# Gathering the first quad of experts by a transposition with a permutation matrix

## The chip, the cores and the metric

The kernel runs on one core of one Trainium2 chip. The metric is the device time of one execution in microseconds (us), as a median of several runs. All times in the text are microseconds unless they are marked ns. The engines are TensorE (PE; its weight loads, PEld, overlap its matmuls), VectorE (DVE), ScalarE (ACT), GpSimd (POOL) and SyncE (SP), whose queue starts the weight DMAs.

## What is computed

A decoder trunk of four layers on 256 tokens of width 1024. Each layer has a token mixer (short convolution, retention, spatial gating MLP, convolution again), a layer norm, a mixture-of-experts FFN with 16 experts in 4 groups (each token takes 2 experts of one group), a second layer norm and a gated embedding. The change is inside the mixture of experts, between the choice of experts and the first expert products:

```
scores = sigmoid(hf @ router_w);  sel = scores + router_b
grp = top_k(sel.reshape(-1, 4, 4), 2)[0].sum(-1);  g_idx = argmax(grp, -1)
in_group = (arange(16) // 4)[None, :] == g_idx[:, None]
_, e_idx = top_k(where(in_group, sel, -inf), 2)
w = take_along_axis(scores, e_idx, -1);  w = w / sum(w)
combine = sum(one_hot(e_idx, 16) * w[..., None], axis=1)
for e in range(16):
    y = y + combine[:, e:e+1] * ((silu(hf @ w_gate[e]) * (hf @ w_up[e])) @ w_down[e])
```

## The kernel before, in words

The 256 tokens lie in two tiles of 128 (`t` = 0, 1), one token per partition. An expert has room for 32 tokens of each tile (CAP), 64 in all; a rank beyond that is handled by a separate path behind a flag, which no layer takes here. The experts are ordered so that four neighbours, a *quad*, are one expert of each group. A token has chosen at most one expert of a quad, so the 4 x 32 places of a quad and a tile can hold each of the 128 tokens of the tile at most once. Two neighbouring experts are a *pair*; there are 4 quads and 8 pairs.

Per layer the stretch runs as follows. `route(L)` on PE makes the logits, DVE makes `chosen` (0 or 1 for each token and expert), PE multiplies it by a triangular matrix and by ones (L1109, L1110), which gives each token's rank at its expert and the expert's total, and then finishes the embedding product (L1088). DVE turns the ranks into `key`: the place of a token at each expert that it chose, 0 elsewhere. `met` and `room` are copies of ranks and totals for later (`ranks_read` tells PE that the two PSUM banks are free). `choose` (L2052) writes, for one tile and some experts, a matrix of 0 and 1 with one row per token and one column per place: 1 where the place number equals the token's entry in the table that it is given.

Two such tables exist. `key` leaves the places that no token has chosen empty. `fill_quads` (L2039 to L2047, a chain of ten small DVE operations, each waiting for the one ahead) makes `spot`: as `key`, but the empty places of a quad are dealt out to the tile's other tokens, so that each quad's matrix is a full permutation of 128. Such a token has weight 0 at that expert, so it adds nothing to the output.

`gather(L, Q, i, bank)` on PE collects the tokens of quad Q: for two of the eight column chunks of `x` and for both tiles it multiplies the 128x128 piece of `x` (as the stationary operand) by the choice matrix, and the result, 128 columns of the model width by 128 places, goes to PSUM, from where ACT copies it to `xg` (`save_gather`). For the quads 1 to 3 that is one transposition per piece with `m.pick` (L1128): the choice matrix is a permutation there, since it comes from `spot`. For quad 0 it is two ordinary float32 matmuls per piece, one for each half of 64 columns (L1133), with `first_choice`, which comes from `key`; `first_choice` is a corner of the `xg` buffer.

The order at the head of `experts(L)` on PE is written out: gather 0 and 1 into PSUM banks 5 and 6, then the four gate products of pair 0 (`wide(0, "gate", 4, s)`, four matmuls of 64x512 each), gather 2 behind the first of them and gather 3 behind the second. Each gate product waits for ACT's copy of its gather (`xg_ready`) and for its weights (`expert_full`), and when it is done its weight slot is free (`experts_used`), which SP's queue waits for to start the next load. The first gate product uses the slot `spare1`, the second `norm0`, and the product after the four gate and one up product `bias0`. On DVE `m.pick` for all quads is made behind the third gate product (its buffer is that product's weight slot).

Of the kernel before, what the change touches and what calls it, by code (L numbers as in the profile page):

```python
# [6 lines left out]
P = 128  # L7
D = 1024
SEQ = 256
T = SEQ // P  # L10
# [8 lines left out]
NE, NG = 16, 4  # L19
# [8 lines left out]
HALF = 64  # L28
CAP = HALF // T
# [187 lines left out]
def build(nc, A, out):  # L217
# [9 lines left out]
    with ctx:  # L227
        def sb(name, *shape, dt=F):
            return ctx.enter_context(nc.sbuf_tensor(name, [P, *shape], dt))

        def sem(name):
            return ctx.enter_context(nc.semaphore(name))
# [25 lines left out]
        x = sb("x", T, D)  # L258
# [32 lines left out]
        key = sb("key", T, NE)  # L291
        big = sb("big", T * NE)
        spot = sb("spot", T, NE)
# [7 lines left out]
        psum = ctx.enter_context(nc.psum_tensor("psum", [P, 8, NB], F))  # L301
# [32 lines left out]
        first_choice = xg[:, 0, KD - 1, :].rearrange("p (t n) -> p t n", t=T)  # L334
# [18 lines left out]
        scratch = [scratch_of(kind) for kind in range(3)]  # L353
# [25 lines left out]
        def quad_rows(v, t):  # L379

            return bass.AP(v.tensor, v.offset + CAP * t, [list(v.ap[0]), [P + CAP * (1 - 2 * t), 2], [HALF, 2], [1, CAP]])
# [39 lines left out]
        flag_ready, pick_ready = sem("flag_ready"), sem("pick_ready")  # L421
# [306 lines left out]
        def _(pe):  # L728
            mm = nc.tensor.matmul
# [391 lines left out]
            def gather(L, Q, i, bank):  # L1121

                m = scratch[L % 3]
                for j in range(2):
                    chunk = slice((2 * i + j) * P, (2 * i + j + 1) * P)
                    for t in range(T):
                        if Q:
                            last = nc.tensor.transpose(quad_rows(psum[:, bank, j * SEQ:(j + 1) * SEQ], t), x[:, t, chunk],  # L1128
                                                       m.pick[:, t, Q * P:(Q + 1) * P])
                            continue  # L1130
                        for h in range(2):
                            rows = slice(h * HALF, (h + 1) * HALF)
                            last = mm(quad_rows(psum[rows, bank, j * SEQ:(j + 1) * SEQ], t), x[:, t, chunk][:, rows],  # L1133
                                      first_choice[:, t, :], start=True, stop=True)
                last.then_inc(xg_in_psum, 1)

            def pair_product(bank, lhs, w, start, stop):
# [17 lines left out]
            def experts(L):  # L1155
# [44 lines left out]
                def more(p):  # L1200
                    if p // 2 + 1 < NG:
                        if p:
                            pe.wait_ge(xg_ready, gathered(p - 1, 0))
                        gather(L, p // 2 + 1, p % 2 * 2, 7)
                        pe.wait_ge(place_ready, turns(L, p))
                        gather(L, p // 2 + 1, p % 2 * 2 + 1, 6)
# [11 lines left out]
                for i in range(2):  # L1218
                    gather(L, 0, i, 5 + i)
# [418 lines left out]
        def _(dve):  # L1638
            steps = [0]

            def step(ins):

                steps[0] += 1
                ins.then_inc(dve_step, 1)

            def link(ins, beside=None):


                step(ins)
                done = steps[0]  # L1650
                if beside is not None:
                    beside()
                dve.wait_ge(dve_step, done)

            tt, ts, stt = nc.vector.tensor_tensor, nc.vector.tensor_scalar, nc.vector.scalar_tensor_tensor
            split, stop = [0], [starts[0][2]]
# [29 lines left out]
            def split_behind(used):  # L1686

                while split[0] < stop[0] and split_after(split[0]) <= used:
                    if split[0] not in whole_slots:
                        split_slot(split[0])  # L1690
                    split[0] += 1
# [263 lines left out]
            def route(L):  # L1955
# [47 lines left out]
                         chosen[:, :, :], ALU.add, ALU.mult))  # L2003
                dve.wait_ge(rank_in_psum, 2 * (L + 1))
                step(ts(big[:, :], psum[:, 4, 0:T * NE], CAP + 0.5, None, ALU.is_gt))
                for t in range(T):
                    choose(first_choice[:, t, :], t, slice(0, 4), key).then_inc(pick_ready, 1)
                ts(met[:, :, :], psum[:, 7, 0:T * NE].rearrange("p (t e) -> p t e", t=T), float(CAP), None, ALU.min
                   ).then_inc(ranks_read, 1)
                ts(room[:, :, :], psum[:, 4, 0:T * NE].rearrange("p (t e) -> p t e", t=T), float(CAP), float(-CAP),  # L2010
                   ALU.min, ALU.add).then_inc(ranks_read, 1)
                link(nc.vector.tensor_reduce(den[:, :], cw[:, :, :], X, ALU.add))
                link(nc.vector.tensor_reduce(bigmax[:, :], big[:, :], X, ALU.max))
                nc.vector.tensor_copy(flag[:, :], bigmax[:, :]).then_inc(flag_ready, 1)
                link(nc.vector.reciprocal(den[:, :], den[:, :]))
                link(stt(comb[:, :, :], cw[:, :, :], 1 / ALPHA, den[:, :].unsqueeze(2).broadcast_to([P, T, NE]),
                         ALU.mult, ALU.mult))
                fill_quads(L)
                split_behind(starts[L][1] - 1)
                dve.wait_ge(experts_used, EXPERT_SLOTS * L + PICK_K + 1)  # L2020
                for part, ranks in ((slice(0, 4), key), (slice(4, NE), spot)):
                    for t in range(T):
                        choose(scratch[L % 3].pick[:, t, part.start * CAP:part.stop * CAP], t, part, ranks
                               ).then_inc(pick_ready, 1)

            def across(v):
# [3 lines left out]
            def fill_quads(L):  # L2030

                def quads_of(v):
                    return v[:, :, :].rearrange("p t (e g) -> p t e g", g=NG)

                def experts_of(v, g):
                    return v[:, :, :].rearrange("p t (e g) -> p t e g", g=NG)[:, :, :, g]

                dve.wait_ge(ranks_read, 2 * (L + 1))
                link(stt(spot[:, :, :], key[:, :, :], CAP + 0.5, chosen[:, :, :], ALU.is_lt, ALU.mult))  # L2039
                link(stt(met[:, :, :], spot[:, :, :], float(2 * P), met[:, :, :], ALU.mult, ALU.add))  # L2040
                link(nc.vector.tensor_reduce(ahead[:, :, :], quads_of(met), X, ALU.add))
                link(ts(experts_of(line, 0), ahead[:, :, :], -1.0, token, ALU.mult, ALU.add))
                for g in range(1, NG):
                    link(tt(experts_of(line, g), experts_of(line, g - 1), experts_of(room, g - 1), ALU.add))
                link(stt(met[:, :, :], room[:, :, :], CAP + 1.0, line[:, :, :], ALU.add, ALU.add))
                link(stt(spot[:, :, :], line[:, :, :], 0.0, met[:, :, :], ALU.is_ge, ALU.mult))
                link(tt(spot[:, :, :], spot[:, :, :], key[:, :, :], ALU.add))  # L2047

            def choose(into, t, part, ranks):

                n = part.stop - part.start
                return tt(into.rearrange("p (e s) -> p e s", e=n), slot_no.unsqueeze(1).broadcast_to([P, n, CAP]),  # L2052
                          ranks[:, t, part].unsqueeze(2).broadcast_to([P, n, CAP]), ALU.is_equal)
# [133 lines left out]
            for L in range(DEPTH):  # L2187
# [12 lines left out]
                add_rows(1, 1)  # L2200
                layer_norm(1, 2 * L, mix_read)
                route(L)
                experts(L)
                dve.sem_inc(general_done, 1)
# [50 lines left out]
```

## Time and profile before

| | |
|---|---|
| median of 3 runs | 1582.77 us (1581.85 to 1584.43) |
| the profiled execution's own time | 1583.45 us |
| span of the profile (first to last instruction) | 1581.6 us |
| PE busy | 1555.6 us, 98% of the span |
| DVE, ACT busy | 743.6 us (47%), 503.4 us (32%) |
| bytes moved by DMA | 534.4 MB, 338 GB/s over the span |

The profile has one page with summaries and a trace behind it. A timeline lists instructions with their start and duration; "x32" means 32 records in a row put together, and a float32 matmul leaves two records, a transposition one. A record of PE ends when its result has landed, so records overlap, and the spacing of their starts is what PE spends on one. In brackets stands how long the engine was idle ahead of the instruction, and what ended that. The chain of waits is followed back from the last instruction, so it is the path that sets the end.

### The profile page before, as it was taken

How to read it: one execution, taken by the hardware profiler on the slowest of the kernel's cores; microseconds unless marked ns; L12 is line 12 of the kernel's file. 1: busy time of each engine (PE TensorE's matmuls, PEld its weight loads, DVE VectorE, ACT ScalarE, POOL GpSimd, SP SyncE). 2: the span in 40 equal slices, each digit the busy share in tenths (PEclk: the TensorE clock that was granted, in tenths of full speed). 3: DMA queues.
4: the chain of work that ended last, by engine and by line, in shares of the span. 5: the costliest groups of instructions: out<-in, count | busy, mean ns of one | idle time of the engine just before them, and what ended most of it. 6: DMA issues, size and time to landing. Idle time of an engine off the chain costs nothing.

```text
span 1581.6 us, 17806 instructions
## 1 busy us (share of the span) xinstructions
PE 1555.6 (98%) x7376; PEld 910.4 (58%) x7384; DVE 743.6 (47%) x1211; ACT 503.4 (32%) x644; POOL 45.6 (3%) x47
## 2 busy tenths in 40 slices
PE   9999999999999999999999999999999999999998
PEld 7873333378877743333788887633334887433335
DVE  5672232284657622221956755612225666332217
ACT  5522222154433213221544443122212552132113
POOL 0000000100000000001020000000000000000010
PEclk9999999999999999999999999999999999999999
DMA  9899999976536999999765457799999678999992
GB/s 363 343 401 375 420 422 421 420 276 250 184 134 239 384 370 422 421 420 421 276 236 200 183 213 318 321 390 422 421 420 416 230 286 347 374 421 422 421 420 95
DMA packets 75147, 534.40 MB, mean 338 GB/s; under 512 B 8976, under 2 KB 9264, under 8 KB 10544
## 3 DMA queue, kind: packets, MB, share of 16 engines
q1 hardware_dynamic: 73728, 530.94, 83.0%
q0 software_dynamic: 1328, 2.21, 0.4%
q8 instruction: 63, 1.03, 0.3%
q14 instruction: 28, 0.23, 0.0%
HBM read 532.06 MB, written 1.05 MB: 337 GB/s over the span
## 4 chain that ended last, share of the span: by engine, by line
PE 87%; DMA 7%; DVE 4%; ACT 1%; issue 1%; POOL 0%; ACTq 0%; DVEq 0%; POOLq 0%
PE psum L1141 38%; PE psum L743 12%; PE psum L745 12%; PE psum L744 12%; DMA raw<-in_experts 6%; PE psum L754 3%; PE psum L1151 2%; PE psum L894 2%; PE psum L1128 1%; DVE w_lo L1659 1%; PE psum L1088 1%; PE psum L1081 1%; PE psum L1133 1%; PE psum L978 1%; DMA raw<-in_slots 1%
## 5 line engine op out<-in xcount | busy, mean ns | idle before, releaser
L1659 DVE TENSOR_TENSOR w_lo<-raw,w_hi 128x2048 fp32r<-128x2048 f32 (+1 forms) x124 | 257.4, 2093 | 179.1 <-ACT w_hi L1358 178.7
L743 PE MATMUL psum<-w_hi,xT_hi 128*128 128x512 f32 x672 | 264.9, 394 | 0.5 <-DVE w_lo L1659 0.5
L1358 ACT ACTIVATE w_hi<-raw 128x2048 fp32r<-128x2048 f32 (+1 forms) x124 | 214.1, 1746 | 150.1 <-PE psum L745 109.2
L745 PE MATMUL psum<-w_hi,xT_lo 128*128 128x512 f32 x672 | 261.8, 390 | 0.0
L744 PE MATMUL psum<-w_lo,xT_hi 128*128 128x512 f32 x672 | 261.5, 389 | 0.0
L1358 ACT ACTIVATE work<-psum 128x512 f32<-128x512 f32 x152 | 85.9, 597 | 297.7 <-PE psum L754 198.3
L1141 PE MATMUL psum<-raw,xg 128*64 128x512 f32 x648 | 152.2, 596 | 2.2 <-ACT work L1358 1.4
L1659 DVE TENSOR_TENSOR work_r<-psum,work_r 128x512 fp32r<-128x512 f32 (+1 forms) x100 | 67.6, 689 | 178.8 <-ACT spare_r L1358 96.0
L1141 PE MATMUL psum<-expert_work,xg 128*64 128x512 f32 x624 | 142.3, 594 | 1.4 <-ACT work L1358 1.4
L743 PEld LDWEIGHTS psum<-w_hi,xT_hi 128*128 128x128 f32 x672 | 126.2, 188 | 27.0 <-DVE w_lo L1659 0.9
L745 PEld LDWEIGHTS psum<-w_hi,xT_lo 128*128 128x128 f32 x672 | 126.1, 188 | 26.6
L744 PEld LDWEIGHTS psum<-w_lo,xT_hi 128*128 128x128 f32 x672 | 126.3, 188 | 25.8 <-issue 0.2
L1358 ACT ACTIVATE work_r<-psum 128x512 fp32r<-128x512 f32 (+1 forms) x100 | 57.7, 595 | 160.9 <-PE psum L1141 155.8
L1358 ACT ACTIVATE xg<-psum 128x512 f32<-128x512 f32 x84 | 47.2, 600 | 183.7 <-PE psum L754 106.1
L1141 PEld LDWEIGHTS psum<-raw,xg 128*64 128x64 f32 x648 | 44.4, 137 | 87.9 <-issue 79.9
L1141 PE MATMUL psum<-expert_work,work 128*64 128x512 f32 x400 | 92.2, 595 | 2.3 <-DMA expert_work<-in_experts 2.3
L1141 PEld LDWEIGHTS psum<-expert_work,xg 128*64 128x64 f32 x624 | 44.6, 137 | 83.6 <-issue 81.4
L743 PE MATMUL psum<-w_hi,work_r 128*128 128x512 f32 x224 | 89.1, 398 | 1.7 <-DVE lent_lo L1659 0.9
L745 PE MATMUL psum<-w_hi,work_r 128*128 128x512 f32 x224 | 87.3, 390 | 0.0
L1141 PE MATMUL psum<-expert_high,xg 128*64 128x512 f32 x360 | 83.8, 594 | 0.1
L1141 PE MATMUL psum<-raw,work 128*64 128x512 f32 x312 | 73.1, 595 | 2.2 <-DMA raw<-in_experts 2.2
L744 PE MATMUL psum<-w_lo,work_r 128*128 128x512 f32 x192 | 74.7, 389 | 0.0
(189 smaller groups left out, 1542.3 us busy)
## 6 DMA issues: line engine op xcount, KB each, us to landing
expert_work<-in_experts SPq DMA_DIRECT2D x128, 1024.0 KB, 14.9
raw<-in_experts SPq DMA_DIRECT2D x120, 1024.0 KB, 15.8
raw<-in_slots SPq DMA_DIRECT2D x116, 1024.0 KB, 4.9
expert_high<-in_experts SPq DMA_DIRECT2D x64, 1024.0 KB, 12.3
expert_spare<-in_experts SPq DMA_DIRECT2D x24, 1024.0 KB, 10.8
expert_norm<-in_experts SPq DMA_DIRECT2D x20, 1024.0 KB, 11.0
expert_bias<-in_experts SPq DMA_DIRECT2D x20, 1024.0 KB, 11.4
lent<-in_slots SPq DMA_DIRECT2D x4, 1024.0 KB, 5.9
```

Source lines behind the costliest of these rows:

```text
L743: mm(out, lhs[0], rhs[0], start=start, stop=False)
L744: mm(out, lhs[0], rhs[1], start=False, stop=False)
L745: return mm(out, lhs[1], rhs[0], start=False, stop=stop)
L754: last = nc.tensor.transpose(psum[:, bank, i * P:(i + 1) * P], c, ident[:, :])
L894: last = mm(bank, x_whole[:, 2 * at + j, 0:P], w[:, 2 * j + c, :], start=start, stop=stop)
L978: last = mm(psum[:, 4 + k % 4, :], sT[:, h, (c + s) * P:(c + s + 1) * P], rv[:, s, h * DV:(h + 1) * DV], start=s == 0, stop=s == c)
L1081: last = mm(psum[:, 4, t * NE:(t + 1) * NE], x_whole[:, j, t * P:(t + 1) * P], rw[:, j, :], start=j == 0, stop=j == KD - 1)
L1088: last = mm(psum[:, 2 * t + c, :], pT[:, j, t * P:(t + 1) * P], whole[:, 2 * j + c, :], start=j == 0, stop=j == 1)
L1141: last = mm(psum[columns(e), bank, :], lhs(j, e), w[:, 2 * j + e, :], start=start and j == 0, stop=stop and j == 1)
L1151: last = mm(psum[:, bank0 + 2 * t + c, :], where[:, t * P:(t + 1) * P], what[i][:, c * NB:(c + 1) * NB], start=start and i == 0, stop=stop ...
L1358: return nc.scalar.activation(dst, src, func)
L1659: return tt(lo, whole, hi.bitcast(F), ALU.subtract)
```

## The change

`fill_quads` is called ahead of the first choices instead of behind the weights `comb`; `first_choice` is made from `spot`, and the quad 0 part of `m.pick` too. `gather` then uses one transposition per piece for quad 0 as for the others. The two copies `met` and `room` move ahead of the first choices, since `fill_quads` reads them.

```
             def gather(L, Q, i, bank):
...
                     for t in range(T):
-                        if Q:
-                            last = nc.tensor.transpose(quad_rows(psum[:, bank, j * SEQ:(j + 1) * SEQ], t), x[:, t, chunk],
-                                                       m.pick[:, t, Q * P:(Q + 1) * P])
-                            continue
-                        for h in range(2):
-                            rows = slice(h * HALF, (h + 1) * HALF)
-                            last = mm(quad_rows(psum[rows, bank, j * SEQ:(j + 1) * SEQ], t), x[:, t, chunk][:, rows],
-                                      first_choice[:, t, :], start=True, stop=True)
+                        choice = m.pick[:, t, Q * P:(Q + 1) * P] if Q else first_choice[:, t, :]
+                        last = nc.tensor.transpose(quad_rows(psum[:, bank, j * SEQ:(j + 1) * SEQ], t), x[:, t, chunk], choice)
                 last.then_inc(xg_in_psum, 1)
...
                 step(ts(big[:, :], psum[:, 4, 0:T * NE], CAP + 0.5, None, ALU.is_gt))
-                for t in range(T):
-                    choose(first_choice[:, t, :], t, slice(0, 4), key).then_inc(pick_ready, 1)
                 ts(met[:, :, :], psum[:, 7, 0:T * NE].rearrange("p (t e) -> p t e", t=T), float(CAP), None, ALU.min
                    ).then_inc(ranks_read, 1)
                 ts(room[:, :, :], psum[:, 4, 0:T * NE].rearrange("p (t e) -> p t e", t=T), float(CAP), float(-CAP),
                    ALU.min, ALU.add).then_inc(ranks_read, 1)
+                fill_quads(L)
+                for t in range(T):
+                    choose(first_choice[:, t, :], t, slice(0, 4), spot).then_inc(pick_ready, 1)
                 link(nc.vector.tensor_reduce(den[:, :], cw[:, :, :], X, ALU.add))
...
-                fill_quads(L)
                 split_behind(starts[L][1] - 1)
                 dve.wait_ge(experts_used, EXPERT_SLOTS * L + PICK_K + 1)
-                for part, ranks in ((slice(0, 4), key), (slice(4, NE), spot)):
+                for part in (slice(0, 4), slice(4, NE)):
                     for t in range(T):
-                        choose(scratch[L % 3].pick[:, t, part.start * CAP:part.stop * CAP], t, part, ranks
+                        choose(scratch[L % 3].pick[:, t, part.start * CAP:part.stop * CAP], t, part, spot
                                ).then_inc(pick_ready, 1)
```

The order of the instructions on VectorE between the ranks and `m.pick`, in layer 0, was this before (`big` is the test for full experts, `den` and `comb` are the weights, `xg` on the left is `first_choice`):

```order
L2005 TENSOR_SCALAR big<-psum 128x32 [waits rank_in_psum,dve_step]
L2052 TENSOR_TENSOR xg<-const,key 128x128 x2
L2008 TENSOR_SCALAR met<-psum 128x32
L2010 TENSOR_SCALAR room<-psum 128x32
L2012 TENSOR_REDUCE den<-cw 128x2
L2013 TENSOR_REDUCE bigmax<-big 128x1 [waits dve_step]
L2014 CAST flag<-bigmax 128x1 [waits dve_step]
L2015 RECIPROCAL den<-den 128x2
L2016 SCALAR_TENSOR_TENSOR comb<-cw,den 128x32 [waits dve_step]
L2039 SCALAR_TENSOR_TENSOR spot<-key,chosen 128x32 [waits ranks_read,dve_step]
```

and is this now (the lines of the changed file are six lower):

```order
L1999 TENSOR_SCALAR big<-psum 128x32 [waits rank_in_psum,dve_step]
L2000 TENSOR_SCALAR met<-psum 128x32
L2002 TENSOR_SCALAR room<-psum 128x32
L2033 SCALAR_TENSOR_TENSOR spot<-key,chosen 128x32 [waits ranks_read]
...
L2041 TENSOR_TENSOR spot<-spot,key 128x32 [waits dve_step]
L2046 TENSOR_TENSOR xg<-const,spot 128x128 [waits dve_step]
L2046 TENSOR_TENSOR xg<-const,spot 128x128
L2007 TENSOR_REDUCE den<-cw 128x2
```

The first choices stood directly behind `big`; now `met`, `room` and the ten operations of the chain stand between them.

On PE, at the head of the experts of layer 0, stood:

```order
L1133 MATMUL psum<-xg,x 64x2x2x32 [waits pick_ready]
L1133 MATMUL psum<-xg,x 64x2x2x32 x15
L1141 MATMUL psum<-expert_spare,xg 64x512 [waits expert_full_spare1,xg_ready,ranks_read]
L1141 MATMUL psum<-expert_spare,xg 64x512 x3
L1133 MATMUL psum<-xg,x 64x2x2x32 x8
L1141 MATMUL psum<-expert_norm,xg 64x512 [waits expert_full_norm0,xg_ready]
```

and there stands now:

```order
L1128 MATMUL psum<-xg,x 128x2x2x32 [waits pick_ready]
L1128 MATMUL psum<-xg,x 128x2x2x32 x7
L1135 MATMUL psum<-expert_spare,xg 64x512 [waits expert_full_spare1,xg_ready,ranks_read]
L1135 MATMUL psum<-expert_spare,xg 64x512 x3
L1128 MATMUL psum<-xg,x 128x2x2x32 x4
L1135 MATMUL psum<-expert_norm,xg 64x512 [waits expert_full_norm0,xg_ready]
```

Nothing changed its place here: 32 matmuls of the four gathers became 16 transpositions, behind the same waits.

## Rows read from the trace of the kernel before

**Rows 1.** The page: the span, and the shares of the chain.
```profile
span 1581.6 us, 17806 instructions
PE 87%; DMA 7%; DVE 4%; ACT 1%; issue 1%; POOL 0%; ACTq 0%; DVEq 0%; POOLq 0%
```
**Rows 2.** Timeline of PE in layer 0: start, duration, instructions, idle ahead.
```profile
115.71 1.97 PE L1133 MATMUL psum<-xg,x 128*64 128x128 f32 x32
117.55 1.94 PE L1141 MATMUL psum<-expert_spare,xg 128*64 128x512 f32 x8
119.29 1.07 PE L1133 MATMUL psum<-xg,x 128*64 128x128 f32 x16
120.16 1.91 PE L1141 MATMUL psum<-expert_norm,xg 128*64 128x512 f32 x8
121.88 1.07 PE L1133 MATMUL psum<-xg,x 128*64 128x128 f32 x16
122.75 3.63 PE L1141 MATMUL psum<-expert_work,xg 128*64 128x512 f32 x16
126.26 1.94 PE L1141 MATMUL psum<-expert_xg,xg 128*64 128x512 f32 x8
...
133.80 1.09 PE L1128 MATMUL psum<-work,x 128*128 128x128 f32 x8
```
**Rows 3.** Timeline of DVE in the same stretch.
```profile
114.09 0.19 DVE L2005 TENSOR_SCALAR big<-psum 128x32 f32<-128x32 f32 x1
114.20 0.48 DVE L2052 TENSOR_TENSOR xg<-const,key 128x128 f32<-128x128 f32 x2
114.60 0.18 DVE L2008 TENSOR_SCALAR met<-psum 128x32 f32<-128x32 f32 x1
114.70 0.18 DVE L2010 TENSOR_SCALAR room<-psum 128x32 f32<-128x32 f32 x1
...
115.72 0.19 DVE L2039 SCALAR_TENSOR_TENSOR spot<-key,chosen 128x32 f32<-128x32 f32 x1
...
117.74 0.19 DVE L2047 TENSOR_TENSOR spot<-spot,key 128x32 f32<-128x32 f32 x1
124.78 0.49 DVE L2052 TENSOR_TENSOR work<-const,key 128x128 f32<-128x128 f32 x2 [6.84 <-PE psum L1141]
```
**Rows 4.** Timeline of ACT in the same stretch.
```profile
116.86 0.60 ACT L1358 ACTIVATE xg<-psum 128x512 f32<-128x512 f32 x1 [6.00 <-PE psum L1133]
...
134.49 1.09 ACT L1358 ACTIVATE xg<-psum 128x512 f32<-128x512 f32 x2 [7.47 <-PE psum L1128]
```
**Rows 5.** Chain of waits in layer 0, in order of time: start, duration, what.
```profile
113.03 0.28 DVE chosen L1996 x2
113.31 0.04 issue
...
119.49 0.87 PE psum L1133 x16
...
142.50 0.87 PE psum L1128 x8
...
273.75 22.68 DMA raw<-in_experts
```
**Rows 6.** Timeline of SP's queue in layer 0: issues of weight loads.
```profile
119.52 0.33 SPq L616 DMA_DIRECT2D expert_spare<-in_experts  x1
122.11 0.33 SPq L616 DMA_DIRECT2D expert_norm<-in_experts  x1
130.48 0.33 SPq L616 DMA_DIRECT2D expert_bias<-in_experts  x1
```
**Rows 7.** Busy time in stretches: five engines, then granted PE clock, DMA share, GB/s.
```profile
127.00:128.00 1.00, 1.00 (x6) 0.14 (x2) 0.95 (x2) 0.02 (x1) 0.00 (x0) 1.00 0.95 401
129.00:130.00 1.00, 1.00 (x8) 0.41 (x6) 0.66 (x4) 0.00 (x0) 0.00 (x0) 1.00 0.12 49
```
**Rows 8.** The same view, of the end of the experts of layer 0.
```profile
290.00:300.00 10.00, 7.94 (x37) 2.27 (x33) 2.13 (x3) 1.77 (x3) 1.29 (x1) 1.00 1.01 422
```

## The prediction

> **What bounds the kernel now.** I read the page first: its chain, followed back from the end, lies on PE for 87% and on DMA for 7% [rows 1], so what counts in this stretch is when PE gets on. Then the timeline of PE at the head of the experts of layer 0 [rows 2], the other layers having the same pattern with the same spacings: all four layers have one such stretch, so each result below counts four times. The reader is to see that PE runs through without an idle entry: gather 0 and 1 (L1133, 32 records) from 115.71, the first gate product at 117.55, gather 2 at 119.29, the second gate product at 120.16, gather 3 at 121.88, the last two gate products from 122.75. Next the timeline of DVE [rows 3]: the first choices start at 114.20 and are finished at 114.20 + 0.48 = 114.68, while PE starts to use them at 115.71. There are 1.03 to spare. The filling chain runs afterwards, from 115.72 to 117.74 + 0.19 = 117.93, and then DVE idles for 6.84, so before the change that chain costs nothing. Last the copies on ACT [rows 4] and the weight loads [rows 6, 7], which come back below.
>
> **What the change takes away.** For two column chunks and two tiles, a gather was 16 records of L1133, and is four transpositions. The chain gives both prices directly [rows 5]: 16 records of L1133 take 0.87, and eight transpositions of L1128, of the same shape and with the same strided output, take 0.87 too; so a gather falls from 0.87 to 0.44. In rows 2 the first two gathers take 117.55 - 115.71 = 1.84 together, and would take 0.87. Over the four gathers PE saves 0.97 + 2 x 0.43 = 1.83 per layer, if nothing else is late. The Trainium skill, "TensorE: Matmul & The Clock Gate", section on the PE-mode transpose, speaks against this: it gives about 275 ns for one transposition of 128x128 in a kernel (measured there in bf16). As an estimate by that page, if PE spent 275 ns on each, a gather would be 1.10, dearer than the 0.87 that it replaces, and the sum below would be + 2.4 per layer, in all 9.6, which is 1592. Eight of them in 0.87 [rows 5] disagree with that as a cost; so in this kernel the figure is a latency of which most overlaps, and this price is no end of my range.
>
> **What the change adds: a wait of PE for the choices.** On DVE the two copies now follow `big` directly. `big` starts at 114.09, the next operation 0.11 later, and `met` and `room` are 0.10 apart [rows 3], so `room` starts at about 114.30 and ends at 114.48. `spot` waits for it; a dependent operation starts 0.04 behind the end of its producer, as in the pause of 0.04 that the chain shows from DVE to PE [rows 5]: 114.52. From the chain's first to its last operation are 117.74 - 115.72 = 2.02 [rows 3], plus 0.19 and 0.04 until the first choice can start: 116.77. Two choices take 0.48: 117.25. PE follows 0.04 later, at 117.29 instead of 115.71. So the gathers start 1.58 later: the choices come 2.57 later, of which 1.03 had been spare. Behind PE's wait for the choices are queued the gathers and all expert products; ACT's copies wait for the gathers.
>
> **A second wait, for the first copy.** The first gate product needs ACT's copy of gather 0. Before, that copy started at 116.86, 1.15 behind the gather's start, and ended at 117.46 [rows 4], while PE was still issuing gather 1 until about 117.55: hidden. Now gather 1 covers only 0.44. For a gather of four transpositions the trace has the start of the copy 134.49 - 133.80 = 0.69 behind the start of the gather [rows 2, 4]. The copy takes 0.60, the pause 0.04: the first gate product starts 1.33 behind the gather's start, at 118.62, though the eight transpositions are issued after 0.87. So PE idles for about 0.46 there, and the saving of the first two gathers shrinks from 0.97 to 117.55 - 115.71 - 1.33 = 0.51. The later copies stay hidden: gather 2 stands behind a whole gate product that takes 119.29 - 117.55 = 1.74.
>
> **The sum for a layer.** First gate product at 118.62; plus 1.74 gives gather 2 at 120.36, plus 0.44 the second gate product at 120.80 (before 120.16), plus 121.88 - 120.16 = 1.72 gather 3 at 122.52, plus 0.44 the last two at 122.96. Before it was 122.75. So PE is 0.21 later: + 1.58 (choices) - 0.51 - 2 x 0.43 (gathers) = + 0.21. Four layers: + 0.84.
>
> **What stays as it is.** `m.pick` waits for the third gate product (its row is the one at 124.78) [rows 3], so it and the product behind it (126.26 in rows 2) move with PE, by the 0.21. The flag and the weights `comb`, which now come behind the choices, are 2.6 later on an engine that then idles for over 6: free; they would cost only if they came later than 126. `split_behind` finds nothing left to split there. No DMA and nothing on GpSimd or SP is moved.
>
> **Does the shift reach the end?** The end of the experts hangs on weight loads: the chain has 22.68 of DMA from 273.75 on [rows 5]. The loads stand still around 129 (share 0.95 at 127 to 128, 0.12 at 129 to 130 [rows 7]) and go on when the product behind the four gate products and one up product gives its slot `bias0` back, at 130.48 [rows 6]. That product moves by the 0.21, so the stream of loads and the end move by the same 0.21. The sum needs no other decision here: the loads hide none of it and add none.
>
> **Bounds.** The step from DVE to PE is made of durations that repeat in all layers; I allow 0.1 either way. A transposition could take 1.09 / 8 = 0.136, if the eight of L1128 in rows 2 are read with the landing of the last, instead of 0.87 / 8: + 0.2 a layer. The first gate product could wait some 0.3 longer if the copy is read later than the pause of 0.04 says. On the other side the copy may start 0.04 sooner, since the last of four transpositions starts 0.33 behind the first and lasts at most 1.09 - 7 x 0.11 = 0.32. So a layer costs between + 0.05 and + 0.8, and with the first copy wholly hidden it would be 0.46 less, - 0.25; the order of waits excludes that, but I keep - 0.25 as the lower end. For four layers: - 1.0 to + 3.2; I take + 0.84, the value that the nearest rows give.
>
> **The rivals.** *Faster: the choices come in time.* If the filling chain were as good as hidden and the gathers started at 115.71, each layer would gain 0.51 + 2 x 0.43 = 1.37, in all 5.5: 1577.3. For it speaks only that the gather itself is cheaper by 1.83; against it, that 2.57 of dependent operations meet 1.03 to spare [rows 3], and the chain cannot run before the ranks. This is also the case that the wait is not where I put it. 4%.
>
> *Slower: a new hole in the loads.* The first gate product ends 1.07 later than before, so the load into `spare1`, issued at 119.52 [rows 6], starts at about 120.6. If the DMA queues had run empty by then, every layer would lose up to 1.07 of transfer time ahead of a DMA-bound end: 4.3 in all, 1587. It decides from the point at which the queue is empty; the share is still 0.95 at 127 to 128 [rows 7], and the last two loads are those of 119.52 and 122.11. The second moves only by 0.64. Against it, then, there are some 5 of backlog. 6%.
>
> *Much slower: the clock.* PE now stands still for about 1.5 ahead of the gathers and 0.5 behind them, with eight transpositions between. Where PE was busy for only 7.94 of 10, the granted clock stayed at 1.00, the 2.4 GHz level [rows 8], and no stretch of the trace shows the other level. If the first two gate products of each layer ran at 1.2 GHz, each would take 1.72 more: 4 x 2 x 1.72 = 13.8, which is 1597. 4%. Against it, too: the trace shows no fall around any of the transpositions that it has; but none of them stands between two waits of this kind.
>
> **How the numbers follow.** The profiled execution took 1583.45, of which 1581.6 is the span; with + 0.84 a profiled execution comes to 1584.3. That execution was 0.68 above the median of the runs, so against the median 1582.77 the forecast is 1583.6. About 0.2% (3.2) is what a measurement of this kernel can tell from no change, and the forecast lies inside it. The range takes the bounds, - 1.0 to + 3.2 around 1582.77, and the spread of single runs beside them: 1581.5 to 1586.0. My forecast has 84%; the three rivals 4, 6 and 4%, and 2% are left for something unseen. Faster by over 0.2% is the first rival and a little: 5%. Slower is the other two and the rest: 11%. Within 0.2%: 84%.
>
> **What would show it.** In the profile of the changed kernel: DVE's two first choices end about 2.6 later relative to `big`; PE has an idle entry of about 1.5 ahead of the first transposition, put down to DVE, and one of about 0.5 ahead of the first gate product, put down to ACT; the four transpositions of a gather take 0.44; the last two gate products start about 0.2 later relative to the rank products (L1109) than before; the load into `bias0` is issued about 0.2 later by the same measure. I am wrong if the idle ahead of the gathers is below 1 (the chain is faster than its rows), if the granted clock falls, or if the loads stand still before 127.

## The result, and the profile after

The changed kernel took 1586.63 us (median of 20 runs, 1583.62 to 1589.58), the kernel before, on the same chip, 1584.05 us (20 runs, 1580.24 to 1585.61). The ratio is 1.002, with a 95% interval of 1.0014 to 1.0026, so the change costs 0.2%: about 3.2 us, between 2.2 and 4.1. The forecast was + 0.84, so the sign was right and the size was off by more than a factor of three.

The page of after answers to [rows 1]: a span of 1584.9 us instead of 1581.6.

The timeline of PE at the head of the experts of layer 0 answers to [rows 2] (start, duration, instructions, idle ahead). The rank product L1109 stands here so that the two kernels can be laid over each other: before, it started at 113.35.

```profile
113.67 0.41 PE L1109 MATMUL psum<-chosen,const 128*128 128x32 f32 x2
...
117.63 1.09 PE L1128 MATMUL psum<-xg,x 128*128 128x128 f32 x8 [1.53 <-DVE xg L2046]
119.02 1.94 PE L1135 MATMUL psum<-expert_spare,xg 128*64 128x512 f32 x8 [0.30 <-issue]
120.88 0.66 PE L1128 MATMUL psum<-xg,x 128*128 128x128 f32 x4
121.47 1.94 PE L1135 MATMUL psum<-expert_norm,xg 128*64 128x512 f32 x8
123.34 0.66 PE L1128 MATMUL psum<-xg,x 128*128 128x128 f32 x4
123.93 3.65 PE L1135 MATMUL psum<-expert_work,xg 128*64 128x512 f32 x16
```

The timeline of DVE answers to [rows 3], that of ACT to [rows 4], that of SP's queue to [rows 6].

```profile
114.41 0.19 DVE L1999 TENSOR_SCALAR big<-psum 128x32 f32<-128x32 f32 x1
...
117.08 0.49 DVE L2046 TENSOR_TENSOR xg<-const,spot 128x128 f32<-128x128 f32 x2
```
```profile
118.32 1.09 ACT L1352 ACTIVATE xg<-psum 128x512 f32<-128x512 f32 x2 [7.15 <-PE psum L1128]
```
```profile
120.98 0.33 SPq L616 DMA_DIRECT2D expert_spare<-in_experts  x1
...
131.69 0.33 SPq L616 DMA_DIRECT2D expert_bias<-in_experts  x1
```

Measured from the rank product, the steps in layer 0 are as follows; layers 1 to 3 have the same spacings within 0.11, but for a fall of the clock in layer 1, which the last section tells of.

| from the start of L1109, us | before | after | shift | forecast of the shift |
|---|---|---|---|---|
| first gather starts | 2.36 | 3.96 | + 1.60 | + 1.58 |
| first gate product starts | 4.20 | 5.35 | + 1.15 | + 1.07 |
| second gate product starts | 6.81 | 7.80 | + 0.99 | + 0.64 |
| last two gate products start | 9.40 | 10.26 | + 0.86 | + 0.21 |

The waits are where the prediction put them. The gap opens at the gathers that stand between gate products: each, with the gate product ahead of it, gives back about 0.15 instead of 0.43. Four layers with + 0.86 are + 3.4, and + 3.2 was measured.

What PE does there is to be seen in its weight loads. A timeline of PEld shows a load ahead of each matmul; the idle in brackets ends when the load can start. Here are the first loads of gather 2 in before, then all of its loads in after, there with the first loads of the second gate product.

```profile
118.86 0.17 PEld L1133 LDWEIGHTS psum<-xg,x 128*64 128x64 f32 x2 [0.26 <-issue]
```
```profile
120.88 0.42 PEld L1128 LDWEIGHTS psum<-xg,x 128*128 128x128 f32 x4 [0.81 <-issue]
121.47 0.20 PEld L1135 LDWEIGHTS psum<-expert_norm,xg 128*64 128x64 f32 x4 [0.17 <-issue]
```

Before, the first weights of the gather were loaded at 118.86, while the gate product still ran: the next load is one ahead. After, the weights of the transposition (128 columns, where those of the gate product have 64) are loaded only at 120.88, in the moment in which the transposition starts, and PEld idles ahead of it for 0.81 instead of 0.26. On the way back the same: at 121.47 the load and the gate product start together. So PE starts anew at each of these two borders. The gate product ahead takes 120.88 - 119.02 = 1.86 until the next can start, instead of 1.74, and the gather 121.47 - 120.88 = 0.59 instead of 0.44.

### The profile page after: what moved, and what is told of

It reads as the page before. It is cut to its first block, busy times and chain, and to the rows that moved or that the text cites. A ratio compares the mean times of both kernels' runs of the same rounds, so it can differ in the third digit from the quotient of the medians.

```text
span 1584.9 us, 17418 instructions
## 1 busy us (share of the span) xinstructions
PE 1552.4 (98%) x7184; PEld 902.0 (57%) x7192; DVE 743.1 (47%) x1211; ACT 503.5 (32%) x644; POOL 45.6 (3%) x47
## 3 DMA queue, kind: packets, MB, share of 16 engines
q8 instruction: 62, 1.02, 0.3%
## 4 chain that ended last, share of the span: by engine, by line
PE 88%; DMA 6%; DVE 4%; ACT 1%; issue 1%; SPq 0%; DVEq 0%; ACTq 0%
PE psum L1135 38%; PE psum L743 12%; PE psum L745 12%; PE psum L744 12%; DMA raw<-in_experts 6%; PE psum L754 3%; PE psum L1145 2%; PE psum L1128 2%; PE psum L894 2%; DVE w_lo L1653 1%; PE psum L1088 1%; PE psum L1081 1%; PE psum L1033 1%; PE psum L978 1%; PE psum L1184 0%
```

## Experiments

Times are compared with the kernel before on the same chip: 1582.59 (27 runs) for the first four, 1583.22 (15 runs) for the last three. Positions are of layer 0, from the rank product, unless another layer is named.

### The order of VectorE alone

The changed kernel, with the old gather put back:

```
-                        choice = m.pick[:, t, Q * P:(Q + 1) * P] if Q else first_choice[:, t, :]
-                        last = nc.tensor.transpose(quad_rows(...), x[:, t, chunk], choice)
+                        if Q:
...
+                        for h in range(2):
+                            rows = slice(h * HALF, (h + 1) * HALF)
+                            last = mm(quad_rows(psum[rows, ...], t), x[:, t, chunk][:, rows], first_choice[:, t, :], ...)
```

> The VectorE order of the changed kernel (filling chain ahead of the first choices), but the gathers of quad 0 as before: two matmuls of 64 columns per piece. It measures the wait by itself. In the trace of the changed kernel the gathers start 3.96 us behind the rank product (L1109) and in that of before 2.36 us, so every theory expects the gathers 1.60 us later in each layer and nothing given back afterwards: the last two gate products 1.60 us later relative to L1109, 6.4 us slower than before in all (about 1590.4 against 1584.0). A theory in which the loads hide part of it at the end of the experts expects clearly less, 3 us or below.

Measured: 1590.18 (4 runs), ratio 1.004 (1.0025 to 1.0055), about + 6.3.

```profile
113.36 0.41 PE L1109 MATMUL psum<-chosen,const 128*128 128x32 f32 x2
...
117.31 1.97 PE L1133 MATMUL psum<-xg,x 128*64 128x128 f32 x32 [1.52 <-DVE xg L2052]
...
124.35 3.63 PE L1141 MATMUL psum<-expert_work,xg 128*64 128x512 f32 x16
```

In the timeline the gathers start at 3.95, and everything behind keeps its spacing of before: the gate products start at 5.79, 8.40 and 10.99, which is about + 1.60 in each of them. So the price of the wait was right, and the whole of it reaches the end: 4 x 1.60 = 6.4.

### The transposition alone

The kernel before, with the gather of after. The identity matrix stands in for the choice matrix, so the choice of the tokens of quad 0 is left out, and the first choices stay early.

```
-                        for h in range(2):
...
+                        choice = m.pick[:, t, Q * P:(Q + 1) * P] if Q else ident[:, :]
+                        last = nc.tensor.transpose(quad_rows(...), x[:, t, chunk], choice)
```

> The VectorE order of before, and transpositions for quad 0, with the identity in the place of the choice matrix: the choice of tokens for quad 0 is left out (the output is another), the number, shape and order of the transpositions is that of the changed kernel and nothing waits longer than before. It measures the gain by itself. Theory of the prediction (a gather of four transpositions costs 0.44 us, the gate products ahead of it 1.72 to 1.74 us as before): the last two gate products start 1.37 us earlier per layer relative to L1109, 5.5 us faster in all. Theory now (changing from gate products to transpositions and back costs about 0.15 us each way, so a gather inside is 0.59 and the product ahead of it 1.86): first gate product 0.45 earlier, then + 0.12 - 0.28 + 0.15 - 0.28, together 0.74 us per layer, 3.0 us faster in all.

Measured: 1578.34 (11 runs), ratio 0.9974 (0.9964 to 0.9983), about - 4.1. This timeline of PE has the gathers without any wait for DVE:

```profile
113.82 0.41 PE L1109 MATMUL psum<-chosen,const 128*128 128x32 f32 x2
...
116.08 1.04 PE L1128 MATMUL psum<-const,x 128*128 128x128 f32 x8
117.42 1.94 PE L1135 MATMUL psum<-expert_spare,xg 128*64 128x512 f32 x8 [0.30 <-issue]
...
122.33 3.65 PE L1135 MATMUL psum<-expert_work,xg 128*64 128x512 f32 x16
```

The last two gate products start at 122.33 - 113.82 = 8.51, 0.89 earlier than before. The prediction's prices would make it 1.37, and with the border they make 0.74. Of the 0.15 more, 0.10 comes from a side that no theory had named: the gathers start at 2.26 here and at 2.36 before. Ahead of them stand products with 128 columns (L1088), so the old gather paid a border at its start, and the transposition does not; the full-width matmuls of the last experiment start at 2.27 too. The rest is the first gate product, which follows the start of the gathers after 1.34 here and after 1.39 in the changed kernel. The shift of this kernel and that of the order alone add up to that of the change within 0.15: 1.60 - 0.89 = 0.71, against 0.86; in the changed kernel the border that was spared at the start lies inside the wait, which makes up 0.10 of the 0.15.

### PE kept busy in its wait

Seven bf16 matmuls on constants, into a bank that nobody reads, fill the wait of the changed kernel:

```
+                pe.wait_ge(ranks_read, 2 * (L + 1))
+                keep_running(7, 7)
                 pe.wait_ge(pick_ready, 3 * T * L + T)
```

> The changed kernel with seven dummy matmuls (bf16, 128x512, bank 7) in TensorE's wait for the choices, about 1.5 us of work in an idle time of 1.5 us. Theory 'order': the loss lies wholly in the order of work; the dummy matmuls change nothing, the time is that of the changed kernel (ratio to before about 1.002). Theory 'clock': in some layers of some executions the granted clock falls to 0.50 behind the gathers, as in layer 1 of the profiled execution (first gate product 3.34 us instead of 1.94), and each such fall costs about 1.6 us; with the dummy matmuls none follows the gathers, and the time is 1 to 2 us below the changed kernel (ratio about 1.001).

Measured: 1586.06 (11 runs), ratio 1.0022 (1.0013 to 1.0031), the ratio of the changed kernel. The offsets are also the same: the last two gate products start 123.72 - 113.45 = 10.27 behind the rank product.

```profile
113.45 0.41 PE L1109 MATMUL psum<-chosen,const 128*128 128x32 f32 x2
...
115.72 1.67 PE L760 MATMUL psum<-const 128*128 128x512 bf16 x7
...
123.72 3.65 PE L1135 MATMUL psum<-expert_work,xg 128*64 128x512 f32 x16
```

What the change costs therefore does not hang on PE standing still as such. The 1.001 of the theory "clock" lies just below the interval; a smaller share of the clock in the median is not excluded by it. Falls do occur in single executions, as the last section tells.

### Three gathers ahead

The changed kernel with gather 2 directly behind gather 0 and 1, so that one pair of borders fewer is passed, and the wait for the first copy is covered:

```
-                for i in range(2):
-                    gather(L, 0, i, 5 + i)
                 pe.wait_ge(ranks_read, 2 * (L + 1))
+                for i in range(3):
+                    gather(L, 0, i, 5 + i)
...
-                    if s < 2:
-                        gather(L, 0, s + 2, (7, 5)[s])
+                    if s == 1:
+                        gather(L, 0, 3, 5)
```

> The changed kernel with gather 2 directly behind gathers 0 and 1, inside the wait for the first copy, instead of behind the first gate product. Theory now (each change between gate products and transpositions costs 0.15 us): the first gate product starts about 1.46 instead of 1.39 us behind the first transposition, then one gather of 0.59 and 0.13 of the product ahead of it are gone: 0.65 us less per layer than the changed kernel, so 0.2 us per layer and 0.8 us in all slower than before. Theory of the prediction (0.44 per gather, changes free): 0.44 - 0.07 = 0.37 us less per layer than the changed kernel, 1.9 us slower than before in all.

Measured: 1583.31 (11 runs), ratio 1.0001 (0.9992 to 1.001).

```profile
113.85 0.41 PE L1109 MATMUL psum<-chosen,const 128*128 128x32 f32 x2
...
117.81 1.53 PE L1128 MATMUL psum<-xg,x 128*128 128x128 f32 x12 [1.53 <-DVE xg L2046]
119.27 1.94 PE L1135 MATMUL psum<-expert_spare,xg 128*64 128x512 f32 x8
...
123.44 3.65 PE L1135 MATMUL psum<-expert_work,xg 128*64 128x512 f32 x16
```

The last two gate products start at 9.59, + 0.19 against before. With the same instructions, the same wait for DVE and another order, 0.67 per layer is back. Two things were moved at once here (the border and the cover of the first copy), so this run alone does not tell their shares. With the 0.30 that the next experiments give for a pair of borders, the other 0.37 is what the prediction's own prices expect of gather 2 in the wait for the copy (0.44 - 0.07).

### Gathers 0 and 1 as before, 2 and 3 transposed together

The kernel before, in which the filling chain runs behind the first choices, in DVE's spare time, and makes a second choice matrix in another corner of `xg`; gathers 2 and 3 use it:

```
-                        if Q:
+                        if Q or i > 1:
+                            choice = m.pick[:, t, Q * P:(Q + 1) * P] if Q else second_choice[:, t, :]
...
-                    if s < 2:
-                        gather(L, 0, s + 2, (7, 5)[s])
+                    if s == 0:
+                        pe.wait_ge(pick_ready, 4 * T * L + 2 * T)
+                        for i in range(2, 4):
+                            gather(L, 0, i, (7, 5)[i - 2])
...
+                fill_quads(L)
+                for t in range(T):
+                    choose(second_choice[:, t, :], t, slice(0, 4), spot).then_inc(pick_ready, 1)
                 link(nc.vector.tensor_reduce(den[:, :], cw[:, :, :], X, ALU.add))
```

> Gathers 0 and 1 as before (key, matmuls in halves of 64 columns, start 2.36 behind the rank product L1109 of the layer); the filling chain stays behind the weights comb on DVE, where PE does not wait for it, and a second set of first choices is made behind it from spot; gathers 2 and 3 are eight transpositions together behind the first gate product. Theory of the change of tile (a transposition between gate products pays about 0.15 when PE enters it and 0.15 when it leaves): the first gate product takes 1.87, the eight transpositions 1.02, the last two gate products start at 8.81 instead of 9.40, so 0.59 a layer and 2.3 in all are gained: 0.9985 of before. Rival, the price of the prediction (0.109 a transposition, nothing for the change): they start at 8.53, 3.5 in all are gained: 0.998. If the chain were waited for after all, the second gather would start late and nothing would be gained.

Measured: 1579.87 (11 runs, 1578.92 to 1582.76), ratio 0.9984 (0.9975 to 0.9993), about - 2.5. In its timelines of PE and of DVE:

```profile
113.21 0.41 PE L1111 MATMUL psum<-chosen,const 128*128 128x32 f32 x2
...
117.41 1.94 PE L1143 MATMUL psum<-expert_spare,xg 128*64 128x512 f32 x8
119.27 1.09 PE L1131 MATMUL psum<-xg,x 128*128 128x128 f32 x8
120.30 1.94 PE L1143 MATMUL psum<-expert_norm,xg 128*64 128x512 f32 x8
122.06 3.60 PE L1143 MATMUL psum<-expert_work,xg 128*64 128x512 f32 x16
```
```profile
117.03 0.49 DVE L2058 TENSOR_TENSOR xg<-const,spot 128x128 f32<-128x128 f32 x2
```

The second choices are ready at 117.52, 1.75 before PE wants them, so no wait was added. (In the edit the chain stands ahead of the weights `comb`, not behind them as was expected; PE does not wait for it there either.) The first gate product takes 1.86, the eight transpositions 1.03, and the last two gate products start at 8.85: 0.55 earlier than before. The theory of the border had said 0.59 and the prices of the prediction 0.87. This kernel beats both the kernel before and the changed one.

### One border more

The changed kernel with gather 3 cut into two halves of two transpositions, the first of them in the middle of the second gate product:

```
-                    wide(0, "gate", 4, s)
+                    wide(0, "gate", 4, s, (lambda: gather(L, 0, 3, 5, (0,))) if s == 1 else None)
...
-                        gather(L, 0, s + 2, (7, 5)[s])
+                        gather(L, 0, s + 2, (7, 5)[s], (0, 1) if s == 0 else (1,))
```

> The changed kernel with gather 3 cut in two: its first two transpositions stand in the middle of the second gate product, its last two behind it. Nothing is added but one more entry into transpositions and one more return. Theory of the change of tile: one more pair of about 0.28 to 0.30, so the last two gate products start at 10.54 to 10.56 behind the rank product instead of 10.26, and the two transpositions in the middle take 0.22 + 0.15 = 0.37 from start to start. Rival, the price of the prediction: 10.26 as in the changed kernel, and 0.22 for two.

Measured in the timeline:

```profile
113.99 0.41 PE L1109 MATMUL psum<-chosen,const 128*128 128x32 f32 x2
...
121.79 1.08 PE L1138 MATMUL psum<-expert_norm,xg 128*64 128x512 f32 x4
122.80 0.44 PE L1128 MATMUL psum<-xg,x 128*128 128x128 f32 x2
123.17 1.08 PE L1138 MATMUL psum<-expert_norm,xg 128*64 128x512 f32 x4
...
124.55 3.65 PE L1138 MATMUL psum<-expert_work,xg 128*64 128x512 f32 x16
```

The last two gate products start at 10.56 instead of 10.26: one more entry and one more return cost 0.30 with no work added, and two transpositions take 123.17 - 122.80 = 0.37. That is the border alone, and the prices of the prediction have no place for it. The one execution took 1587.31.

### Is it the transposition or the width of the weights?

The kernel before, with one ordinary float32 matmul for a 128x128 piece of `x` instead of two of 64 columns; no transposition is used for quad 0:

```
-                        for h in range(2):
-                            rows = slice(h * HALF, (h + 1) * HALF)
-                            last = mm(quad_rows(psum[rows, ...], t), x[:, t, chunk][:, rows], first_choice[:, t, :], ...)
+                        last = mm(quad_rows(psum[:, ...], t), x[:, t, chunk], first_choice[:, t, :], ...)
```

> The kernel before with one ordinary float32 matmul per 128x128 piece of x instead of two of 64 columns; everything else as before. It tells whether the change costs because of the transposition or because the weights go from 64 columns (gate product) to 128. If the transposition is what costs: gather 2 behind the first gate product takes 0.87 or less, the gate product ahead of it 1.74, and the last two gate products start at 9.40 or earlier. If the width costs: the gate product ahead takes 1.87 and the gather about 0.15 more than the same matmuls take without a change ahead and behind.

Measured in the timelines of PE and of PEld:

```profile
113.37 0.41 PE L1109 MATMUL psum<-chosen,const 128*128 128x32 f32 x2
...
115.64 1.95 PE L1131 MATMUL psum<-xg,x 128*128 128x128 f32 x16
117.51 1.94 PE L1139 MATMUL psum<-expert_spare,xg 128*64 128x512 f32 x8
119.38 1.16 PE L1131 MATMUL psum<-xg,x 128*128 128x128 f32 x8
120.47 1.94 PE L1139 MATMUL psum<-expert_norm,xg 128*64 128x512 f32 x8
...
123.42 3.65 PE L1139 MATMUL psum<-expert_work,xg 128*64 128x512 f32 x16
```
```profile
115.64 1.75 PEld L1131 LDWEIGHTS psum<-xg,x 128*128 128x128 f32 x15 [0.24 <-issue]
...
119.38 0.97 PEld L1131 LDWEIGHTS psum<-xg,x 128*128 128x128 f32 x8 [0.81 <-issue]
```

The gate product ahead now takes 119.38 - 117.51 = 1.87, PEld idles for 0.81, and the eight records of a gather take 120.47 - 119.38 = 1.09. At the head the loads stand 0.11 apart (fifteen in 1.75, the last one 0.19 long), which is 0.89 for eight; there, behind products of the same width (L1088), PEld idles for only 0.24. So both sides of the border are paid, 0.13 in the product ahead and 0.20 in the gather, by ordinary matmuls. It is the width of the weights that costs, going from 64 columns to 128 and back, and not the transposition. In the rows the width goes together with the tile, 128*64 for the one and 128*128 for the other, and no run tells these two apart. The last two gate products start at 10.05 instead of 9.40; the one execution took 1585.34, 2.1 above the median of before.

The Trainium skill, "TensorEngine Tiling (Array Packing)", section "Key Properties", states such a rule: a change of the tiling mode, other than a change of the tile alone, drains TensorE. The PEld rows of this run and of after agree with it: PEld idles for 0.81 ahead of the first load of 128 columns, and in the experiment with one border more a pair of changes costs 0.30.

## Why the prediction was wrong in size

**The wait for the choices: right.** The choices end 117.57 - 114.41 = 3.16 behind the start of `big`, against 0.59 before [rows 3]: 2.57 later, as forecast. PE shows an idle of 1.53 put down to DVE, and the gathers start 1.60 later (forecast 1.58). The order of VectorE alone showed that this term is paid in full.

**The wait for the first copy: right, 0.06 short.** The first gate product starts 1.39 behind the gather's start, forecast 1.33. The copy starts 0.69 behind it as forecast and ends at 118.92; the product starts 0.10 behind that end, and I had taken 0.04. The bounds had 0.3 for it. The profile shows the idle ahead as 0.30 and puts it down to issue, not as about 0.5 put down to ACT: it counts from the end of the last transposition's record (118.72), the prediction from the last issue.

**The price of a gather between gate products: wrong; this is the step that failed.** I took eight transpositions at 0.87 from a row of the chain [rows 5] and halved it. That is the cost inside a run of equal products. Here four stand between products with weights of 64 columns, and PE pays the border twice: 0.15 in the gather itself and 0.12 to 0.15 in the gate product ahead, which I had left at 1.74 and 1.72 as if its spacing could not change. Two gathers a layer miss 0.27 and 0.30; with 0.06 for the copy and 0.02 for the start that is the whole difference, 0.86 - 0.21 = 0.65. The kernels with the transposition alone, with one border more, with full width and with the mixed gathers all give about this price. The upper bound of + 3.2 equals the measured cost by luck: it was added up from a longer wait for the copy (0.3 a layer), dearer single transpositions (0.2) and the step from DVE (0.1), of which 0.06, nothing and 0.02 came.

The trace of before had it. This is its timeline of PE behind the rows shown as [rows 2], and the load of L1213 in PEld:

```profile
128.13 0.44 PE L1213 MATMUL psum<-const,work 128*128 128x128 f32 x2
128.50 1.94 PE L1141 MATMUL psum<-expert_bias,xg 128*64 128x512 f32 x8
...
134.82 1.51 PE L1141 MATMUL psum<-raw,xg 128*64 128x512 f32 x6
```
```profile
128.13 0.20 PEld L1213 LDWEIGHTS psum<-const,work 128*128 128x128 f32 x2 [0.81 <-issue]
```

The eight transpositions at 133.80 [rows 2] take until 134.82, 1.02, when they follow a gate product; two of L1213 take 0.37, not 0.22; and the gate product ahead of L1213 takes 128.13 - 126.26 = 1.87 [rows 2], not 1.74. I had looked at the row at 133.80 and read its 1.09 as a bound of 0.136 for each transposition, which scales with their number. It is a price per border, so four transpositions pay as much as eight (0.59 - 0.44 = 0.15, and 1.02 - 0.87 = 0.15).

**The other rivals.** *The choices in time* did not come. *A new hole in the loads* did not either: the load into `spare1` is issued 1.14 later by the rank product, yet the DMA queues still move at full rate until 129 and run empty behind it, as before, only later (granted clock, DMA share and GB/s are the last three columns):

```profile
128.00:129.00 1.00, 1.00 (x8) 0.24 (x4) 0.82 (x3) 0.23 (x1) 0.00 (x0) 1.00 0.93 393
129.00:130.00 1.00, 1.00 (x6) 0.40 (x6) 0.61 (x3) 0.00 (x0) 0.00 (x0) 1.00 0.40 156
```

The load into `bias0` is issued 131.69 - 113.67 = 18.02 behind the rank product, before 17.13: + 0.89, the shift of PE, as the prediction said of its own smaller number. *The clock* came in single layers, as the last section tells. The prediction says that no stretch of the trace of before shows the other level; in fact the granted clock is 0.52 in the stretch 1580 to 1581, when PE has finished, and no term hung on that.

**Does the shift reach the end?** Yes, by the medians of all six kernels that were timed in several runs. Four times the shift of the last two gate products stands beside the measured change (ratio times 1583, its interval in brackets):

| kernel | 4 x shift, us | measured, us |
|---|---|---|
| changed kernel | + 3.4 | + 3.2 (2.2 to 4.1) |
| order of VectorE alone | + 6.4 | + 6.3 (4.0 to 8.7) |
| transposition alone | - 3.6 | - 4.1 (- 5.7 to - 2.7) |
| PE kept busy | + 3.5 | + 3.5 (2.1 to 4.9) |
| three gathers ahead | + 0.8 | + 0.2 (- 1.3 to 1.6) |
| mixed | - 2.2 | - 2.5 (- 4.0 to - 1.1) |

In the chain of after, the wait for the last load of layer 0 is as long as before (22.72, and 22.68 in [rows 5]) and starts 274.97 - 113.67 = 161.30 behind the rank product instead of 160.40, which is + 0.90:

```profile
274.97 22.72 DMA raw<-in_experts
```

A single execution does not show this for every layer. From the rank product to the last expert product the two profiled executions differ by + 0.95, + 1.40, + 0.61 and + 0.03 in layers 0 to 3, where the last two gate products differ by + 0.86, + 2.50 (with the fall of the clock), + 0.85 and + 0.76.

**The figure of 275 ns.** The estimate by the Trainium skill, "TensorE: Matmul & The Clock Gate", section on the PE-mode transpose, 275 ns for each transposition and 1592 in all, is not borne out as a cost: within a run they stay 0.11 apart, also here (eight of L1128 in 1.09 with the landing of the last). As the duration of a single one it fits: 1.04 - 7 x 0.11 = 0.27 in the kernel with the transposition alone. I was right to leave it out, but I looked for the price of one transposition where the question was what stands next to it.

## What to carry to other kernels

A short group of matmuls with weights of another width, put between long ones, paid PE's restart on both of its sides here, 0.30 in all; price an inserted group from a row in which it stands between the same neighbours, as the spacing of starts of the group and of the product ahead. Count such borders when an order is written, and put what has the same width together: eight transpositions in one run paid the pair of borders once, where two gathers of four paid it twice. (Three gathers in one run gave back almost all that the change had lost, but part of that by filling the wait for the copy.) And when an operation gets cheaper only if it waits for something, use it just where its input is ready anyway: the mixed kernel took half the transpositions, added no wait, and was the faster one, by 0.16% against before.

## What was not expected of the hardware

The restart when the width of the weights changes is the first point: about 0.30 us for the way there and back at the 2.4 GHz level (granted clock 1.00), with PEld idle for 0.81 instead of 0.26, for transpositions and ordinary matmuls alike. It also shows why float32 matmuls in two halves of 64 columns had been a good choice for a gather among gate products: no border (0.87 for a gather, where full width costs 1.09 and 0.13 of the product ahead). Transposing in halves of 64 columns might join both advantages; it wasn't tried. The Trainium skill, "TensorEngine Tiling (Array Packing)", section "Restrictions and Gotchas", lists the float32 transposition among what column tiling excludes. No run here shows that.

The second is a fall of the clock behind the new wait. The rival that I gave 4% did happen, in one layer of the profiled execution of after, not in all four. The stretches of layer 1 (columns as in [rows 7]; PE's busy time is the second number):

```profile
557.00:558.00 1.00, 0.37 (x1) 0.00 (x0) 0.83 (x6) 0.00 (x0) 0.00 (x0) 1.00 1.12 467
558.00:559.00 1.00, 0.10 (x1) 0.11 (x2) 0.90 (x6) 0.00 (x0) 0.00 (x0) 1.00 0.98 410
...
561.00:562.00 1.00, 1.00 (x5) 0.40 (x4) 0.00 (x0) 0.00 (x0) 0.00 (x0) 0.50 1.07 442
```
```profile
560.29 3.34 PE L1135 MATMUL psum<-expert_spare,xg 128*64 128x512 f32 x8 [0.30 <-issue]
...
1345.72 4.52 PE L1088 MATMUL psum<-raw,emb 128*128 128x512 f32 x6
```

PE stood idle for most of 557.4 to 558.9; by 561 the granted clock had fallen to 0.50, the 1.2 GHz level, and the first gate product took 3.34 instead of 1.94. The layer lost 1.64 by it. The kernel with one border more had the same in layer 3 (a first gate product of 3.43). The other layers of these two, and all layers of the order of VectorE alone and of three gathers ahead, have the same idle of about 1.53 and no fall behind it, and with PE kept busy there was none in that place.

But falls came elsewhere too, while PE was busy: in the profiled execution of after L1088 of layer 3 took 4.52 instead of 2.82 under a granted clock of 0.50, ahead of the stretch that was changed. The profiled executions of the order alone, of PE kept busy and of three gathers ahead each have one such fall in the same place of a layer. So each of the five profiles in which the first choices come late has one or two falls, and the four in which they come early have none while PE works. What decides when it falls stays open.

Whether falls are a part of the 3.2 is not shown either. Of the 20 runs of the changed kernel, 12 have a mean granted clock of 0.998 or less and took 1587.5 in the mean; the other 8 took 1585.2. Of the 42 runs of the kernel before that were timed beside the experiments, 10 have so low a clock. An estimate from these numbers is (12 / 20 - 10 / 42) x 2.4 = 0.9 us. Against it, four times the shift makes 3.4 without any fall, and filling the wait did not move the median.
